# Two layers' depthwise convolution: one channel tile's taps on GpSimd, the other's on VectorE

## What was changed

For both layers, GpSimd computes all 31 taps of channel tile 1, each tap as a product into `tapped` (two alternating buffers, the space of `conf_sq`), a drain, and a sum into `conf`. VectorE keeps the taps of channel tile 0 in the same eight groups. VectorE signals `conf_padded` when the gated input stands, and `conf_done` now counts two signals, one from each engine.

```diff
--- before.py
+++ after.py
@@ -2529,6 +2529,7 @@
     sb_l, ret_p = (sb(n, [P, 4, W3]) for n in ("sb_l", "ret_p"))
     conf = m.att_T
     conf_sq = sb("conf_sq", [P, 2, SEQ])
+    tapped = conf_sq
     conf_rs = sb("conf_rs", [P, SEQ])
     turned = m.o_T[:, :, :].rearrange("p (i c) t -> p i c t", i=2)
     turn_tmp = sb("turn_tmp", [P, 2, SEQ])
@@ -2545,7 +2546,7 @@
     filled, drained = ([sem(f"{n}{b}") for b in range(BANKS)] for n in ("bank_filled2_", "bank_drained2_"))
 
     total = {"x_ready": 4, "root": 8, "sum_squared": 8, "scaled": 4, "vec_set": 1, "h_hi": 16, "h_lo": 16, "w_hi": PIECES,
-             "w_lo": PIECES, "out_used": 3, "down_used": 10, "y_split": 4, "conf_done": 1,
+             "w_lo": PIECES, "out_used": 3, "down_used": 10, "y_split": 4, "conf_done": 2, "conf_padded": 1,
              "conf_centred": 1, "conf_squared": 1, "conf_out": 1, "turned": 2, "sb_biased": 4, "soft_ln": 4, "sb_masked": 4,
              "sb_arg": 4, "sb_exp": 4, "ret_masked": 4, "ret_centred": 1, "ret_squared": 1, "conf_rooted": 1,
              "ret_rooted": 1, "tap_scaled": FF, "conv_done": FF, "silu_done": FF, "hid_done": FF,
@@ -2626,6 +2627,17 @@
         pool.wait_ge(S["scaled"], 1)
         pool.memset(padded[:, :, 0:TAPS - 1], 0.0)
         pool.memset(sc_pad[:, :, 0:2], 0.0).then_inc(pads_zero, 1)
+        for l in range(2):
+            signalled(pool, l, "conf_padded", 1)
+            for k in range(TAPS):
+                src, tap = padded[:, 1, k:k + SEQ], v("conf_dw_w_2", 2 * k + 1)
+                if k == 0:
+                    pool.tensor_scalar(conf[:, 1, :], src, tap, v("conf_dw_b_2", 1), ALU.mult, ALU.add)
+                else:
+                    pool.tensor_scalar(tapped[:, k % 2, :], src, tap, None, ALU.mult)
+                    pool.drain()
+                    pool.tensor_tensor(conf[:, 1, :], conf[:, 1, :], tapped[:, k % 2, :], ALU.add)
+            pool.drain().then_inc(S["conf_done"], 1)
 
     def layers_sync(sp):
         sp.wait_ge(S["scaled"], 1)
@@ -2820,7 +2832,7 @@
             signalled(pe, l, "ret_squared", 1)
             b = free("ret_var")
             pe.matmul(m.ps[:, b, :], m.c("pair_ones"), ret_sq[:, :, :], start=True, stop=True).then_inc(filled[b], 1)
-            signalled(pe, l, "conf_done", 1)
+            signalled(pe, l, "conf_done", 2)
             b = free("conf_mean")
             for c in range(2):
                 mm = pe.matmul(m.ps[:, b, 0:SEQ], m.c("ones"), conf[:, c, :], start=(c == 0), stop=(c == 1))
@@ -3084,13 +3096,11 @@
 
             def conf_taps(first, last):
                 for k in range(first, last):
-                    for c in range(2):
-                        src = padded[:, c, k:k + SEQ]
-                        tap = v("conf_dw_w_2", 2 * k + c)
-                        if k == 0:
-                            dve.tensor_scalar(conf[:, c, :], src, tap, v("conf_dw_b_2", c), ALU.mult, ALU.add)
-                        else:
-                            dve.scalar_tensor_tensor(conf[:, c, :], src, tap, conf[:, c, :], ALU.mult, ALU.add)
+                    src, tap = padded[:, 0, k:k + SEQ], v("conf_dw_w_2", 2 * k)
+                    if k == 0:
+                        dve.tensor_scalar(conf[:, 0, :], src, tap, v("conf_dw_b_2", 0), ALU.mult, ALU.add)
+                    else:
+                        dve.scalar_tensor_tensor(conf[:, 0, :], src, tap, conf[:, 0, :], ALU.mult, ALU.add)
                     dve.drain()
 
             scales(0)
@@ -3118,6 +3128,7 @@
             dve.drain().then_inc(drained[b_next], 1)
             if l == 0:
                 dve.wait_ge(pads_zero, 1)
+            dve.drain().then_inc(S["conf_padded"], 1)
             conf_taps(0, 5)
             split_low(4)
             conf_taps(5, 10)
```

## What the kernel has to compute

```python
CONF_KERNEL = 31          # taps; 256 channels = 2 tiles of 128 partitions; 256 tokens

def conformer_conv(a, gate, dw_w, dw_b, ln_g, ln_b):
    h = a * jax.nn.sigmoid(gate)
    h = causal_dwconv(h, dw_w) + dw_b.astype(h.dtype)
    return jax.nn.silu(layer_norm(h, ln_g, ln_b))

def second_block(x, ...):
    for l in range(DEPTH_2):                      # 2 layers
        h = rms_norm_2(x, norm_mix_pre[l])
        proj = h @ w_in[l]
        (c_a, c_gate, sb_q, sb_k, sb_v, r_q, r_k, r_v, r_g,
         sc_b, sc_c, sc_h) = jnp.split(proj, N_IN_SLICES, axis=-1)
        y_conf = conformer_conv(c_a, c_gate, conf_dw_w[l], conf_dw_b[l], conf_ln_g[l], conf_ln_b[l])
        ...
        mix = jnp.concatenate([y_conf, y_sb, y_ret, y_sc], axis=-1) @ w_out[l]
        x = x + rms_norm_2(mix, norm_mix_post[l])
        f = conv_ffn(rms_norm_2(x, norm_ffn_pre[l]), ffn_up[l], ffn_conv_w[l], ffn_down[l])
        x = x + rms_norm_2(f, norm_ffn_post[l])
    return x
```

## Where the time went without the edit

| what | value |
|---|---|
| time, median of 3 executions (lowest to highest) | 1383.67 us (1383.53 to 1385.92) |
| profiled execution: its own time / its span | 1382.37 us / 1380.5 us |
| TensorE (PE) busy | 1183.2 us, 86% |
| TensorE weight load (PEld) busy | 944.8 us, 68% |
| VectorE (DVE) busy | 744.0 us, 54% |
| ScalarE (ACT) busy | 490.4 us, 36% |
| GpSimd (POOL) busy | 2.9 us, 0%, 12 instructions |
| tap accumulations on VectorE (L3093), 128x256 float32 | 120 instructions, 52.8 us, mean 481 ns |
| splits on VectorE (L3082), 128x2048 | 80 instructions, 182.8 us, mean 2291 ns |

### Profiler output for the unedited kernel

The page is one execution under the profiler, slowest core; times in us unless marked ns, Lnnn a source line. Parts: engine busy times, 40 slices in busy tenths (PEclk is TensorE's granted clock), DMA queues, the critical chain, the costliest instruction groups (busy, mean ns, idle before and its releaser), DMA issues.

```text
span 1380.5 us, 22574 instructions
## 1 busy us (share of the span) xinstructions
PE 1183.2 (86%) x9519; PEld 944.8 (68%) x9519; DVE 744.0 (54%) x1148; ACT 490.4 (36%) x674; POOL 2.9 (0%) x12
## 2 busy tenths in 40 slices
PE   7999999999465664745757999999999999999998
PEld 6988898995121221312212998899998998899997
DVE  5484855665010110101101899877777899877776
ACT  4543434422000000000001655744445555744444
POOL 0000000000000000000000000000000000000000
PEclk9999999999787787868788999999999999999999
DMA  8841204899999999999999835566655435576650
GB/s 267 283 137 46 78 4 157 290 386 360 427 427 428 425 425 429 424 427 427 426 425 393 269 123 153 178 205 189 191 169 183 159 108 165 181 208 189 184 153 31
DMA packets 180985, 349.50 MB, mean 253 GB/s; under 512 B 8140, under 2 KB 154737, under 8 KB 167954
## 3 DMA queue, kind: packets, MB, share of 16 engines
q1 hardware_dynamic: 180394, 347.40, 69.4%
q10 hardware_dynamic: 488, 0.62, 0.2%
HBM read 346.93 MB, written 3.43 MB: 254 GB/s over the span
## 4 chain that ended last, share of the span: by engine, by line
PE 59%; DMA 16%; DVE 2%; issue 2%; SPq 1%; ACT 1%; DVEq 1%; ACTq 0%
PE ps L2734 25%; PE ps L2770 12%; DMA expert_ring<-in_w_expert_up 7%; PE ps L1929 6%; DMA expert_top<-in_w_expert_up 4%; PE ps L1960 4%; DMA expert_early<-in_w_expert_up 2%; PE ps L1602 2%; DMA expert_ring<-in_w_expert_gate 2%; PE ps L1917 2%; PE ps L1974 2%; PE ps L2746 2%; PE ps L2708 2%; DMA expert_ring<-in_w_expert_down 1%; SPq L2066 1%
## 5 line engine op out<-in xcount | busy, mean ns | idle before, releaser
L1929 PE MATMUL ps<-expert_ring,w_slot 128*32 128x512 f32 x640 | 114.4, 712 | 97.3 <-DMA expert_ring<-in_w_expert_gate 43.9
L3082 DVE TENSOR_TENSOR w_lo<-expert_early,w_hi 128x2048 fp32r<-128x2048 f32 x80 | 182.8, 2291 | 26.2 <-ACT w_hi L2876 22.9
L2002 DVE TENSOR_TENSOR hT<-ps,hT 128x512 f32<-128x512 f32 x8 | 8.5, 1068 | 343.5 <-PE ps L1929 343.5
L2876 ACT ACTIVATE w_hi<-expert_early 128x2048 fp32r<-128x2048 f32 x80 | 153.0, 1919 | 56.6 <-PE ps L2770 33.8
L1929 PEld LDWEIGHTS ps<-expert_ring,w_slot 128*32 128x32 f32 x640 | 30.4, 129 | 161.7 <-issue 161.6
L2734 PE MATMUL ps<-x_hi,w_hi 128*128 128x256 f32 x960 | 134.2, 282 | 0.0
L2734 PE MATMUL ps<-x_hi,w_lo 128*128 128x256 f32 x960 | 134.1, 282 | 0.0
L2734 PE MATMUL ps<-x_lo,w_hi 128*128 128x256 f32 x960 | 132.3, 280 | 0.0
L2734 PEld LDWEIGHTS ps<-x_hi,w_hi 128*128 128x128 f32 x960 | 122.9, 188 | 3.8 <-issue 1.6
L2734 PEld LDWEIGHTS ps<-x_hi,w_lo 128*128 128x128 f32 x960 | 123.0, 190 | 0.0
L2734 PEld LDWEIGHTS ps<-x_lo,w_hi 128*128 128x128 f32 x960 | 121.0, 188 | 0.0
(11 more groups left out here) (520 smaller groups left out, 2153.4 us busy)
## 6 DMA issues: line engine op xcount, KB each, us to landing
expert_ring<-in_w_expert_gate SPq DMA_DIRECT2D x22, 2048.0 KB, 28.9
expert_ring<-in_w_expert_up SPq DMA_DIRECT2D x18, 2048.0 KB, 29.1
expert_early<-in_ffn_up SPq DMA_DIRECT2D x36, 1024.0 KB, 6.1
expert_ring<-in_w_expert_down SPq DMA_DIRECT2D x14, 2048.0 KB, 29.8
w_slot<-in_w_in SPq DMA_DIRECT2D x27, 1024.0 KB, 5.5
expert_early<-in_w_in SPq DMA_DIRECT2D x20, 1024.0 KB, 5.7
expert_early<-in_ffn_down SPq DMA_DIRECT2D x18, 1024.0 KB, 4.9
expert_early<-in_w_expert_gate SPq DMA_DIRECT2D x6, 2048.0 KB, 28.0
```

What stands on the lines that cost most here:

```text
L1929: mm = pe.matmul(m.ps[rows_of(e), b, :], x_quad[:, k, rows_of(e)], w[e][:, k, :], start=(k == 0), stop=(k == KC - 1))
L2876: act.activation(w_hi[:, half_slot(l, i), :], raw_slot(m, i), ACT.Copy).then_inc(S["w_hi"], 1)
L3082: dve.tensor_tensor(w_lo[:, s, :], raw_slot(m, i), w_hi[:, s, :].bitcast(F32), ALU.subtract).then_inc(S["w_lo"], 1)
```

## Timing with the edit

New time over old: 1.0118, so slower.

The changed kernel took 1400.51 us (median of 4 executions, 1399.2 to 1402.18), against 1383.6 us for the kernel before: a ratio of 1.0118, with a 95% interval of 1.0104 to 1.0132. It is slower by about 17 us.

What follows compares the result with a forecast made beforehand. The prediction took TensorE to bound the tap-making stage; removing VectorE's taps earned almost nothing and GpSimd ended 20 us early, so the terms summed to zero: 1384.5 us, likeliest unchanged, range 1381 to 1400 us.

Steps and rivals of the forecast that it cites:

- What bounds the stage, and what the removal earns: Mixing stage where taps are made: TensorE bounds it, busy 416.65 of 420 us; removing VectorE's 14.5 us a layer earns almost nothing.
- The deadline: GpSimd's 31 taps must be done between 779.75 and 848.75 us, which leaves 69 us, or 2.2 us a tap.
- GpSimd's own price: GpSimd's taps: product 0.3 to 0.6 us, sum 0.6 to 0.9 us, in all 28 to 47 us, ending by 827 us.
- The sum is then zero.: Mixing stages: removal earns almost nothing and GpSimd ends 20 us early, so the change in time sums to zero.
- the likeliest case: Whole kernel: time unchanged at 1384.5 us, with chance 0.5 for within 0.2%.
- The rival: VectorE and GpSimd block each other at SBUF: up to 11 us a layer; 6 us each gives 1396 us; slower: 0.45.
- VectorE's own delay: VectorE's splits could reach TensorE late, but with 14.5 us less to do it can lose about that much first.

## Review

### Why the kernel became slower, and the prediction judged

The main cause is shown: GpSimd's 31 taps end after TensorE asks for them, because VectorE's splits (subtractions of 128x2048 with both inputs in SBUF) hold them up. GpSimd needed 76.4 us in the first layer, where it had about 70. TensorE stood still for 6.8 us in the first layer and 5.2 us in the second, and its work right behind took 3.7 us longer: 15.7 of the 17.4 us that the profiled execution lost. With nine splits a layer taken off VectorE (the subtraction left out, ScalarE writing a copy in its place) and all 31 taps left on GpSimd, GpSimd needed 59.3 us and the kernel took 1383.65 us; the same replacement without the change took 1384.86 us. With eight of the taps given back to VectorE, the kernel took 1384.79 us, beside 1384.17 us before the change.

*What bounds the stage, and what the removal earns.* The prediction said that TensorE bounds it and that 14.5 us less work a layer on VectorE earn nothing. Right. From its first products with the low part of the input (`x_lo`) to the end of the projections, in the first layer, TensorE took 81.0 us before and after. When eight taps were given back and GpSimd was in time, the kernel was no faster than before. One reading on the way was wrong: the prediction said that little of TensorE's 3 us of idle time waits for VectorE, but 2.8 of the 3.35 us in the two mixing stages do, 1.9 us for the scaled identity (`scale_eye`) and 0.9 us for a low part of the weights (`w_lo`). None of it waits for taps, and after the change the same waits take 1.9 and 0.9 us again, so the conclusion holds.

*The deadline.* The prediction gave GpSimd 69 us for its 31 taps, 2.2 us a tap. Right, and the useful number: it had 69.7 us, from 780.71 to about 850.4 us, and took 2.46 us a tap.

*GpSimd's own price.* The estimate, from memsets, was 0.9 to 1.5 us a tap, 28 to 47 us a layer. Too low: a product cost 0.93 us beside VectorE passes with one input in PSUM, not 0.3 to 0.6; a sum 0.74 us, within the 0.6 to 0.9 estimated; and the gap of 0.15 us at the drain between them was not counted. That is 1.8 us a tap, about 55 us a layer. It still fits the deadline of about 70 us, so this error alone would not have turned the result; but it shrank the margin to 15 us, and the hold-up, 76.4 less 55 or about 21 us, was more than that. On top of the 47 us that the estimate allowed at most, the same hold-up would have come to 68 us, just inside the deadline. By these sums the loss needed both terms, and the prediction's sum had one of them too small and the other at zero.

*"The sum is then zero."* So ended the prediction's sum for the likeliest case, and this is the step that failed: it was summed as though the two engines ran freely beside each other, and contention was left to a rival. The trace shows GpSimd passes of 0.7 to 0.9 us becoming 2.1 to 3.4 us when they meet a split of 2.29 us. Moving nine splits away gave back 17.1 us in the first layer and 15.3 in the second. Without them GpSimd ended 10 us before TensorE asked. The other 4 us of the first layer's 21 stood there still (59.3 less 55), with VectorE's accumulations beside GpSimd's passes; no run took these away, so that they are the reason is likely and not shown.

*The rival.* In it the two engines hold each other up at SBUF. It had 61 to 80 us for both engines together, up to 11 us late in each layer, and 1396 us for a middle of 6 us each. Measured were 76.4 and 74.8 us and 6.8 and 5.2 us of standing still. The mechanism was right, but it was given the smaller chance, and that its total came so near is partly luck: it was made of 33 us of VectorE's passes that GpSimd could not overlap, where about 21 us were lost to them, and of 28 to 47 us of GpSimd's own, where 55 us were needed. Its 1396 us also counted nothing for the slower work behind each wait. The Trainium skill, "SBUF — State Buffer", section "Who interferes with whom", says that a VectorE instruction with two SBUF inputs contends with a GpSimd instruction that reads SBUF, and that one with at most one, outside the modes that take both of VectorE's ports, does not. The traces agree: VectorE's accumulations with both inputs in SBUF went from 0.48 to 0.64 us on the mean in the first mixing stage, while its passes of 128x384 with one input in PSUM kept their 0.56 us.

*VectorE's own delay.* The prediction had said that splits could come late to TensorE, and that VectorE could lose about what it saved. It lost much of it: with about 29 us of passes taken away its busy time fell by 6.1 us (accumulations went from 0.48 to 0.64 us, splits from 2.29 to as much as 2.82 us). TensorE's waits for VectorE stayed as they were.

*What was left out.* Behind each wait TensorE ran slower: the next 6.6 us of work took 8.8 and 8.1 us, at a mean granted clock of 0.76 and 0.90 in the two 10 us windows of the first layer, the first of which holds most of the standing still too. The four matmuls right behind the wait took 2.08 us where they had taken 1.03 us: the lower of the two levels, 1.2 in place of 2.4 GHz. With all but 0.6 to 0.7 us of each wait filled by other products, and GpSimd as late as ever, the clock stayed at 1.00, the work took 6.6 us and the kernel 1395.08 us in place of 1400.51. So 3.7 us of the loss are the clock's and 12.0 us the standing still; the 1.65 us that are left stand in the profile before the first tap and are not explained. The profile of the kernel with eight taps given back is as late at the same matmul (849.70 us, against 847.89 before the change and 849.54 with it), and its median, 1384.79 us, is that of before the change within the noise.

*The number.* The prediction was 1384.5 us, with a range of 1381 to 1400 us. The median of 1400.5 us lies at the upper end of the range, half a microsecond above 1400. The point was 16 us too low, since it was the time of the case in which GpSimd is early.

### What to carry to other kernels

Work given to an idle engine has a deadline: divide the time from when its input stands to when the bounding engine asks by the number of steps, and compare that with the step's price beside its neighbour, not alone. Look through the neighbour's passes for long ones with both inputs in SBUF, since here such a pass of 2.29 us made the GpSimd pass that met it 1.4 to 2.4 us longer, and nine of them cost 17 us in one layer and 15 us in the other. If the sum comes out near the deadline, give part of the work back (with 8 of 31 taps given back the loss was gone here), and add to any stall of TensorE what its clock costs afterwards. Ask first whether the bounding engine waits for the work at all: here it did not, and the kernel was at best as fast as before.

### What the runs showed of the hardware that was not expected

A product by a scalar (one tensor read) cost GpSimd more than a sum of two tensors of the same 128x256 size: 0.92 to 0.93 us against 0.72 to 0.74 us at best. The Trainium skill, "GPSIMD Engine Reference", section "When to use GPSIMD", puts GpSimd at about twice VectorE's time for two-input operations and at roughly line-rate for one-input ones. For the sum this trace agrees (0.74 us, where a VectorE sum or product of two tensors of this size took 0.42 us before the change); for the product it does not: VectorE's scale-and-bias pass over the same input took 0.41 us, less than half. GpSimd's own first tap, which scales and adds a bias in one pass, took 0.66 us, less than the plain product. Two such passes are in the profile of the changed kernel; the reason stays open.

A float32 product of 128x512 constants on TensorE is two instructions in the profile and took 0.87 us; the filling was first sized as though one instruction were one product.
